# Residual rows from the x units by TensorE, and the conv-half units of the output projection behind the values

**Profiler page.** One profiled execution on the slowest core, in us unless ns is written; L12 is line 12 of the kernel. 1 busy time (PEld: TensorE's weight loads), 2 busy tenths in 40 slices (PEclk: granted clock), 3 DMA queues, 4 the chain that ended last, 5 costly groups with the idle time before them and its releaser, 6 DMA issues.

```text
span 679.5 us, 7336 instructions; the slowest of 8 cores (670.7 to 679.5 us)
## 1 busy us (share of the span) xinstructions
PE 560.8 (83%) x2614; PEld 252.9 (37%) x2614; DVE 158.0 (23%) x269; ACT 123.7 (18%) x196; POOL 21.6 (3%) x31
## 2 busy tenths in 40 slices
PE   3999999899999999539999999996656765666566
PEld 3888873233248677312333233321212211211112
DVE  3644449646622100203111100111001000000000
ACT  4434412332313121202211111110001000000000
POOL 0100002301020000000000000000000000000000
PEclk9999999898999999668888888888999889999998
DMA  8999959999999999999999999999999999998996
GB/s 241 287 345 317 336 196 298 328 341 312 284 332 336 321 341 338 322 324 312 339 342 315 338 339 319 342 334 324 337 333 332 334 333 314 334 330 291 310 352 232
DMA packets 56836, 216.30 MB, mean 318 GB/s; under 512 B 3488, under 2 KB 3616, under 8 KB 56736
## 3 DMA queue, kind: packets, MB, share of 16 engines
q1 hardware_dynamic: 56576, 215.23, 96.3%
q10 hardware_dynamic: 224, 0.59, 0.4%
HBM read 215.29 MB, written 0.52 MB: 318 GB/s over the span
## 4 chain that ended last, share of the span: by engine, by line
PE 47%; DMA 35%; SPq 9%; DVE 5%; issue 3%; ACT 1%; DVEq 0%; ACTq 0%
PE bank L1233 20%; DMA w_raw<-in_w_down 20%; PE bank L1105 12%; SPq L506 9%; DMA w_raw<-in_w_gate 6%; DMA w_raw<-in_w_up 6%; PE bank L1310 2%; PE bank L1325 2%; PE bank L1311 2%; PE bank L1312 2%; PE bank L1259 2%; DMA resid<-in_x_own 1%; DMA w_raw<-in_w_k 1%; DVE rot_a L835 1%; DVE k_ssq L828 1%
## 5 line engine op out<-in xcount | busy, mean ns | idle before, releaser
L1233 PE MATMUL bank<-w_raw,fn 128*64 128x512 f32 x704 | 185.5, 681 | 28.8 <-DMA w_raw<-in_w_up 14.7
L1233 PE MATMUL bank<-w_raw,hid 128*64 128x512 f32 x344 | 86.2, 622 | 48.0 <-DMA w_raw<-in_w_down 48.0
L1233 PEld LDWEIGHTS bank<-w_raw,fn 128*64 128x64 f32 x704 | 55.7, 152 | 148.2 <-issue 147.6
L626 ACT ACTIVATE bottom<-bank 64x512 f32<-64x512 f32 x37 | 22.0, 594 | 302.7 <-PE bank L1233 288.3
L1233 PEld LDWEIGHTS bank<-w_raw,hid 128*64 128x64 f32 x344 | 25.5, 140 | 108.0 <-issue 107.9
L1233 PE MATMUL bank<-w_raw,own 128*64 128x512 f32 x256 | 63.0, 618 | 0.0
L1105 PE MATMUL bank<-wh,xh 128*128 128x512 f32 x128 | 50.4, 405 | 10.3 <-ACT wh L600 10.3
L1105 PE MATMUL bank<-w_lo,xh 128*128 128x512 f32 x128 | 49.3, 395 | 0.0
L1105 PE MATMUL bank<-wh,w_lo 128*128 128x512 f32 x128 | 48.7, 389 | 0.0
L1233 PE MATMUL bank<-w_raw,mix 128*64 128x512 f32 x128 | 33.7, 675 | 1.1 <-DVE mix L1056 1.1
L1031 DVE TENSOR_TENSOR resid<-bank,resid 64x512 f32<-64x512 f32 x7 | 4.8, 683 | 125.1 <-PE bank L1233 108.5
(11 more groups left out here) (145 smaller groups left out, 392.8 us busy)
## 6 DMA issues: line engine op xcount, KB each, us to landing
w_raw<-in_w_gate SPq DMA_DIRECT2D x44, 1024.0 KB, 19.4
w_raw<-in_w_up SPq DMA_DIRECT2D x44, 1024.0 KB, 21.5
w_raw<-in_w_down SPq DMA_DIRECT2D x43, 1024.0 KB, 12.6
w_raw<-in_w_in SPq DMA_DIRECT2D x32, 1024.0 KB, 22.0
w_raw<-in_w_out SPq DMA_DIRECT2D x16, 1024.0 KB, 18.7
w_raw<-in_w_v SPq DMA_DIRECT2D x8, 1024.0 KB, 17.7
w_raw<-in_w_k SPq DMA_DIRECT2D x7, 1024.0 KB, 22.5
w_raw<-in_x_rows SPq DMA_DIRECT2D x4, 1024.0 KB, 13.1
```

What stands on the lines that cost most here:

```text
L626: act.activation(bottom[:, n % 2, :], bank[OWN:P, BANK[b], :], ACT.Copy).then_inc(s_bottom, 1)
L1233: ins = pe.matmul(bank[rows, BANK[b], :], operand[:, skip + k, 0:OWN], w[:, kk * NB:(kk + 1) * NB], start=first and k < 2, stop=last and k ...
```

**Timings so far.**

| what | before |
|---|---|
| time, median of 3 runs (lowest to highest) | 685.91 us (684.77 to 686.71) |
| profiled execution: span of its slowest core | 679.5 us |
| spans of the 8 cores | 670.7 to 679.5 us |
| PE busy | 560.8 us, 83% |
| weight load, DVE, ACT busy | 252.9, 158.0, 123.7 us |
| moved by DMA | 216.30 MB, mean 318 GB/s |
| weight queue (q1) | 96.3% of 16 engines' span |
| ScalarE's queue (q10), `x_own` and `pack_a` | 0.59 MB, 0.4% |
| chain that ended last | PE 47%, DMA 35%, SyncE's queue 9%, DVE 5%, issue 3% |

**Computes.**

```python
xn = rms_norm(h_res, attn_norm_w[l])
proj = jnp.einsum('bsd,de->bse', xn, w_in[l])          # q, k, v, gate_b, gate_c, hc
...
attn = diff_attention(q, k, v, lam)
attn = rms_norm(attn, subln_w[l], SUBLN_EPS) * (1.0 - lam_init)
conv = gate_b * causal_depthwise_conv(gate_c * hc, conv_w[l])
mixed = jnp.concatenate([attn, conv], axis=-1)
h_res = h_res + jnp.einsum('bse,ed->bsd', mixed, w_out[l])
fn = rms_norm(h_res, ffn_norm_w[l])
g = jnp.einsum('bsd,df->bsf', fn, w_gate[l])
u = jnp.einsum('bsd,df->bsf', fn, w_up[l])
h_res = h_res + jnp.einsum('bsf,fd->bsd', jax.nn.silu(g) * u, w_down[l])
```

**Modification.**

- The `x_own` input, its DMA and its semaphores go. Instead TensorE multiplies the first 64 rows of each x unit by the identity into the bank of that 512-column block (`own_rows`), as the start of the sum that P and O go on with; two of these matmuls come inside unit B0.3, one behind pair 1 of the x tiles and one behind pair 3. The lo rows of an x unit are written over it, so they wait for this matmul.
- The eight P units, in the load order too, come behind V7 and not between the pairs. The turn of the attention rows comes behind P2.0.
- Each residual block is then one add of the bank's two halves.

```diff
-X_PART = "X0 V0 X1 V1 P0.0 P0.1 V2 P1.0 P1.1 X2 V3 P2.0 P2.1 V4 P3.0 P3.1 X3 V5 V6 V7"
+X_PART = "X0 V0 X1 V1 V2 X2 V3 V4 X3 V5 V6 V7"
+CONV_PART = [f"P{b}.{m}" for b in range(DB) for m in range(2)]
+ATTN_TURN_BEHIND = "P2.0"
...
-ORDER = STREAM.split() + BEFORE_X + X_PART.split() + AFTER_X
+ORDER = STREAM.split() + BEFORE_X + X_PART.split() + CONV_PART + AFTER_X
...
-CONV_BEHIND = {1: ["P0.0", "P0.1"], 2: ["P1.0", "P1.1"], 3: ["P2.0", "P2.1"], 4: ["P3.0", "P3.1"]}
+RESID_BEFORE_X, RESID_BEHIND_X = {("B0.3", 0): 0, ("B0.3", 1): 1}, {1: 2, 3: 3}
...
-        PAIR_STEPS += [("P", name) for name in CONV_BEHIND.get(_p - 1, [])]
+PAIR_STEPS += [("P", name) for name in CONV_PART]
...
-                if b == 0:
-                    act.dma_start(resid[:, :], x_own).then_inc(s_resid, 16)
...
                 dve.wait_ge(s_rhi, p + 1)
+                if p % 2 == 0:
+                    dve.wait_ge(s_rown, p // 2 + 1)
...
-            dve.wait_ge(s_resid, 16)
             for b in range(DB):
-                add_resid(f"O{b}", b)
+                add_bottom(resid[:, b * NB:(b + 1) * NB], f"O{b}")
...
+            def own_rows(m):
+                n, b = place(f"X{m}"), BANK[f"P{m}"]
+                pe.wait_ge(*landed(f"X{m}"))
+                if m < 2:
+                    pe.wait_ge(s_scored, HEADS)
+                else:
+                    pe.wait_ge(s_mixc, m - 1)
+                pe.matmul(bank[0:OWN, b, :], ident[0:OWN, 0:OWN], w_raw[n][0:OWN, 0:NB], start=True,
+                          stop=False).then_inc(s_rown, 1)
...
                     if p < 2:
                         b_turn(p)
+                    if p in RESID_BEHIND_X:
+                        own_rows(RESID_BEHIND_X[p])
...
+            pe.wait_ge(s_mixc, 2)
+            for name in CONV_PART:
+                unit(name, mix, CT, first=False, last=False).then_inc(s_used, 1)
+                if name == ATTN_TURN_BEHIND:
+                    attn_turn()
...
                     if m == 0 and i == 0:
-                        attn_turn()
                         pe.wait_ge(s_mixa, 1)
```

More of the change, by code:

```diff
@@ L230, in halo_keep, with build @@
     return keep
-def build(nc, x_turned, x_rows, x_own, w_k, w_v, w_in, w_out, w_gate, w_up, w_down, pack_a, pack_b, mask_row, out):
+def build(nc, x_turned, x_rows, w_k, w_v, w_in, w_out, w_gate, w_up, w_down, pack_a, pack_b, mask_row, out):
     K = 1024
@@ L353, in build @@
     s_first = [sem(f"first_tiles_loaded{n}") for n in range(4)]
-    s_resid = sem("resid_loaded")
+    s_rown = sem("own_rows_added")
     s_last = [sem(f"last_tiles_loaded{n}") for n in range(UK)]
@@ L1028, in add_resid @@
                 dve.wait_ge(s_used, DONE[last_of(b)])
-                if step > 0:
-                    dve.wait_ge(s_evac, NTH[b])
+                dve.wait_ge(s_evac, NTH[b])
                 dve.tensor_tensor(part, bank[0:OWN, BANK[b], :], part, ALU.add).then_inc(s_res, 1)
@@ L1086, in _ @@
             for b in range(DB - 1):
-                add_resid(f"D{b}", DB + b)
+                add_resid(f"D{b}", b)
             b = f"D{DB - 1}"
@@ L1092, in _ @@
             dve.tensor_tensor(part, bottom[:, NTH[b] % 2, :], part, ALU.add).then_inc(s_res, 1)
-            dve.wait_ge(s_res, 2 * DB)
+            dve.wait_ge(s_res, DB)
             dve.wait_ge(s_used, DONE[LAST])
@@ L1204, in gated_turn @@
                 ins.then_inc(s_gturn, 1)
+            def own_rows(m):
[7 more added lines that the diff above has]
+                          stop=False).then_inc(s_rown, 1)
             def side(name, step):
                 at_step = name, step
+                if at_step in RESID_BEFORE_X:
+                    own_rows(RESID_BEFORE_X[at_step])
                 if at_step == X_SUM_AT:
@@ L1233, in unit @@
                     ins = pe.matmul(bank[rows, BANK[b], :], operand[:, skip + k, 0:OWN], w[:, kk * NB:(kk + 1) * NB],
-                                    start=first and k < 2, stop=last and k >= tiles - 2)
+                                    start=k < 2 and (first if k == 0 else b[0] != "O"), stop=last and k >= tiles - 2)
                 if b[0] in "CH":
@@ L1449 @@
                                  np.tile(lam[None], (P, 1))], axis=1)
-        maps.append({"x_turned": in_halves(turned), "x_rows": in_halves(by_rows),
-                     "x_own": np.ascontiguousarray(mine[:OWN]), **shared, "pack_a": np.ascontiguousarray(pack_a),
+        maps.append({"x_turned": in_halves(turned), "x_rows": in_halves(by_rows), **shared, "pack_a": np.ascontiguousarray(pack_a),
                      "pack_b": np.ascontiguousarray(pack_b), "mask_row": key_mask(order, core)[None, :]})
```

**Forecast.** The prediction took the weight stream, not TensorE, to bound the kernel. A stall of +5.5 us less 1.6 us for 0.52 MB not loaded gave about +3.5 to +4 us: 689.4 us, range 685.3 to 692.8 us.

**Effect.** Change in run time: +0.79%.

| what | before | after |
|---|---|---|
| time, median | 685.61 us | 691.95 us |
| ratio, with its 95% interval | | 1.0079 (1.0059 to 1.0099), +5.4 us (4.0 to 6.8) |
| profiled execution: span of its slowest core | 679.5 us | 691.3 us |
| PE busy | 560.8 us | 545.1 us |
| moved by DMA, mean rate | 216.30 MB, 318 GB/s | 215.77 MB, 312 GB/s |

The account below looks back on a forecast made before the run.

Parts of the forecast that it names:

- That the stream bounds the kernel, and TensorE's waits do not: From 200 to 600 us: DMA share 1.00 at 330 GB/s, PE partly idle, so only stream time reaches the end.
- gate and up start perhaps 20 us sooner: After the x part: G and U start perhaps 20 us earlier and run sooner into units that have not landed.
- The count of places: X part: 21 places plus 53 units used by V5's end let 74 be issued; the next place comes with X3.
- When V5 and X3 end: X part after the change: V5 should end near 254.5 us, and X3 frees the next place near 260 us.
- The stall of 5 to 6 us: Before X3's place: stream dry about 1.3 units, plus about 2 us until data flows, 5 to 6 us stalled.
- The gain of 1.6 us from 0.52 MB not loaded: Weight stream: 0.52 MB less to move, at 330 GB/s 1.6 us gained.
- The net, +3.5 to +4 us: Whole kernel: +5.5 us of stall less 1.6 us of saved load, about +3.5 to +4 us.
- That nothing gives the stall back: After the stall: the stream has no idle share in 262 to 600 us, so the 5 to 6 us stay lost.
- an estimated 75.3: By 260 us: stream moved 80.1 MB at 308 GB/s, less 1.1 MB of small loads, 75.3 units of 1.05 MB.

Follow-up runs that it names:

- the order change alone: Kernel before with the P units behind V7 and the attention turn behind P2.0, `x_own` still loaded: 686.86 us, ratio 1.0021.
- the residual rows alone: Changed kernel with the P units back between the pairs and the attention turn before O0, x_own not loaded: 683.1 us, ratio 0.9963.

**Why the prediction was right, and which terms were off.**

It said slower, 689.4 us with 685.3 to 692.8 us, and the kernel took 691.95 us, +5.4 us (4.0 to 6.8) by the ratio. The main cause of the measured outcome is the one it named: with the P units (the conv half of the output projection) behind the values, TensorE frees too few places in SBUF while it works on the x part, and the stream of weights, which bounds the kernel, stands still for 8.1 us between 240 and 270 us (mean DMA share of the eight cores 0.73, before 1.00). Giving the stream places back by putting four P units between the pairs brought the kernel to 683.99 us (kernel before: 685.37); taking four places away from a kernel that had no hole made it 12 us slower; and with the changed order kept but a third of the matmuls of the x tiles left out, there was no hole and the kernel was faster than before (677.23 us, kernel before: 682.04).

- **That the stream bounds the kernel, and TensorE's waits do not.** Right. The prediction had gate and up start perhaps 20 us sooner; they do by 18.9 us on the mean of the cores (295.6 against 314.5 us), and TensorE's idle time before those matmuls, on cores with a like granted clock, grows from about 47 to about 74 us. Before, the DMA share was 1.00 at 330 GB/s from 200 to 600 us. The Trainium skill, DMA: Bandwidth & Descriptors, section "Bandwidth", says that with both cores of an HBM domain streaming each gets roughly half of its bandwidth, about 358 GB/s; this trace, with all eight streaming, stays 8% under that.
- **The count of places: 74 units may be issued once V5 (the sixth pair of value weights) has ended, the next with X3 (the last x unit).** Right to the unit: the 73rd load goes out behind V4, the 74th behind V5 and the next with X3.
- **When V5 and X3 end.** Predicted 254.5 and 260 us, measured 256.45 and 262.11 us on the slowest core; the load that X3 lets in goes out at 261.7 us on the mean of the cores. The term that was mis-sized is TensorE's added work, the four `own_rows` matmuls that bring the residual rows. The chain of before puts V5's end at 219.75 + 4 x 7.56 + 1.90 = 251.9 us without them; the prediction had 2.6 us more and did not say for what. The chain after has 1.00 us for each, 4.0 us in all, ahead of V5's end. With the P units left between the pairs this work costs nothing (683.1 us, the kernel before 685.37); behind the order change it delays every place: with the order change alone the load behind X3 goes out at 257.3 us, 4.4 us sooner, and 4.3 us of stream are idle in place of 8.1.
- **The stall of 5 to 6 us.** Too small: 8.1 us on the mean of the cores, 6.3 to 10.8 us on single ones. The prediction's own terms, 1.3 units of 3.2 us and 2 us until data flows, make 6.1 us, of which it used 5.5. X3's later end adds 1.7 us. The start was a little shorter than the 2 us, about 1.6 us on the mean of the cores. That makes 7.4 us; the last 0.7 us are open. That the trace has three dry spells and not one adds nothing: what counts is when the 74th unit would have been moved and when the 75th starts. On the slowest core 3.19 MB were moved from 248 to 264 us, 9.7 us of stream at 330 GB/s, so 6.3 us are idle, in however many pieces.
- **The gain of 1.6 us from 0.52 MB not loaded.** Not contradicted: with the residual rows alone the kernel took 683.1 us, -2.5 us (-4.0 to -1.0), which has 1.6 in it. This run also starts gate and up sooner, so it does not measure the load by itself.
- **The net, +3.5 to +4 us.** Measured +5.4 us; the miss is the stall's, as 8.1 - 1.6 = 6.5 us lies in the interval (4.0 to 6.8).
- **That nothing gives the stall back.** Right for the changed kernel within 2 us (8.0 us slower than with the residual rows alone, for 8.1 us of idle stream). With the order change alone +1.4 us was measured where 4.3 us stood idle, and the stream had not caught up by 300 us (4.2 us behind the kernel before). Some 2 us are so given back somewhere, about as much as the difference is uncertain, and this stays open.

**What to carry to other kernels.**

Where a stream of loads bounds a kernel, look at an order of work by the places that it frees, and when, and not by the waits that it saves on an engine with time to spare. Count units used plus places against the units that the stream can have moved by that moment; here 74 against an estimated 75.3 was enough for a stall. The stall lasts from the end of the last unit that was let in to the first data of the next, and its cost is that time once, however many short dry spells lie on the way. Work put ahead of the scarce moment counts twice: a P unit took 1.7 us and freed a place worth 3.2 us of stream, so two of them shortened the hole by 2.2 us and two more by 3.3 us, not by 6.4. An engine that waits for weights later anyway gained nothing here by arriving sooner, and small work added to it was free or dear by the stretch in which it stood.

**What the runs showed of the hardware.**

- **A matmul without a partner.** In the stretch before the x part, on the chain of the changed kernel, 16 records of the units' matmuls take 3.58 us, and the two records of one `own_rows` 1.00 us:

```profile
188.12 3.58 PE bank L1248 x16
191.70 1.00 PE bank L1216 x2
192.70 1.01 PE bank L1248 x4
193.71 1.00 PE bank L1216 x2
```

  Two unit matmuls of 512 columns, one into rows 0 to 63 of the bank and one into 64 to 127, have four records and take 1.01 us (in a row of four such pairs 3.58 us, 0.90 us each); one `own_rows` matmul (the residual rows through the identity) of 512 columns has two records and takes 1.00 us. The Trainium skill, TensorE: Matmul & The Clock Gate, section "Part 3: Packing small matmuls — row/col tiling", says that small matmuls in different parts of the array run at the same time; this trace agrees for two halves of 64 columns, 1.01 us for the pair against 1.00 us for one. That a kernel with `own_rows` in pairs would save 2 us of TensorE's time is an estimate from these rows and wasn't tried.
- **From issue to first data.** After the loads issued at 256.53 and 262.19 us into an idle stream, the first data came near 258.2 and 263.7 us, 1.5 to 1.7 us later. The windows of the same core:

```profile
257.60:258.00 0.40, 0.40 (x3) 0.32 (x3) 0.00 (x0) 0.00 (x0) 0.00 (x0) 1.00 0.00 0
258.00:258.20 0.20, 0.20 (x3) 0.16 (x2) 0.00 (x0) 0.00 (x0) 0.00 (x0) 1.00 0.00 0
258.20:258.40 0.20, 0.20 (x3) 0.16 (x2) 0.00 (x0) 0.00 (x0) 0.00 (x0) 1.00 1.60 185
263.40:263.60 0.20, 0.20 (x8) 0.20 (x6) 0.00 (x0) 0.00 (x0) 0.00 (x0) 1.00 0.00 0
263.60:263.80 0.20, 0.20 (x8) 0.20 (x6) 0.00 (x0) 0.00 (x0) 0.00 (x0) 1.00 0.15 20
```

  Behind the load that X3 lets in, the first data took from 1.0 us (core 0, issued at 260.73 us) to 2.5 us (core 5, issued at 263.11 us) on the eight cores. The Trainium skill, DMA: Bandwidth & Descriptors, section "Latency and other measured facts", has about 0.6 us to the first byte for a DMA issued from SyncE or ScalarE; the measurement here is 1.7 to 4 times that. Of the three dry spells only the last one's start lengthened the stall.
